# Value-row sums run six value blocks later, first value gather behind the first product of gates and keys

### What does this kernel compute?

```python
u_sel = u[experts]
v_sel = v[experts]
act = jax.nn.gelu(jnp.einsum("nd,nhkd->nhk", xb, u_sel).astype(F32))
coeff = (gates * act).astype(xb.dtype)
return jnp.einsum("nhk,nhkd->nd", coeff, v_sel)
```

### Which lines change?

VectorE adds gathered row p in the turn of block p + 6 instead of block p; the last six adds come after the last block. GpSimd issues the first value gather after the first product of gates and keys of the layer (`c_ready`), where before it waited only for the dot products. Buffers, their number and the wait of gather p for sum p - 8 stay.

```diff
+LAG = 6
...
             def experts(l):
+                def add_got(p):
+
+                    s = p % len(V_GOT)
+                    dve.wait_ge(got_loaded[s], got_count(l, s, 0, p // len(V_GOT) + 1))
+                    if p:
+                        dve.wait_ge(add_done, l * P + p)
+                    dve.scalar_tensor_tensor(out=pg(Y_GOT, 2), in0=pg(V_GOT[s], 2), scalar=coef[:, p:p + 1], in1=pg(Y_GOT, 2), op0=mul, op1=add).then_inc(add_done, 1)
...
-                    s = b % len(V_GOT)
-                    dve.wait_ge(got_loaded[s], got_count(l, s, 0, b // len(V_GOT) + 1))
-                    if b:
-                        dve.wait_ge(add_done, l * P + b)
-                    dve.scalar_tensor_tensor(out=pg(Y_GOT, 2), in0=pg(V_GOT[s], 2), scalar=coef[:, b:b + 1], in1=pg(Y_GOT, 2), op0=mul, op1=add).then_inc(add_done, 1)
+                    if b >= LAG:
+                        add_got(b - LAG)
+                for p in range(NK - LAG, NK):
+                    add_got(p)
...
                 for p in range(P):
+                    if p == 0:
+                        pool.wait_ge(c_ready, l * NK + 1)
                     if p == 5:
                         pool.wait_ge(gate_stored[1], 16 * (N_GRAN // 2) * (l + 1))
```

### Where does the old version spend its time?

One profiled execution on the slowest core, in us unless ns is written; L12 is line 12 of the kernel. 1 busy time (PEld: TensorE's weight loads), 2 busy tenths in 40 slices (PEclk: granted clock), 3 DMA queues, 4 the chain that ended last, 5 costly groups with the idle time before them and its releaser, 6 DMA issues.

```text
span 4343.0 us, 52668 instructions
## 1 busy us (share of the span) xinstructions
PE 3936.1 (91%) x20314; PEld 3425.3 (79%) x20314; DVE 2689.2 (62%) x4394; ACT 1813.0 (42%) x2737; POOL 2023.7 (47%) x1038
## 2 busy tenths in 40 slices
PE   7899768898989998999978997688999899899997
PEld 5578557698989997888856886566999899788886
DVE  3624684248886637887646247822588766388876
ACT  4542443232337753333344424432323577433332
POOL 3333223347775544554233323243588755454551
PEclk9999889999989999999989998899999999999999
DMA  2110101237778879999621101012488788799994
GB/s 100 64 59 11 39 10 68 93 127 270 267 254 290 308 269 364 348 359 361 223 97 63 59 16 39 15 70 95 136 290 285 254 294 308 288 370 351 352 363 153
DMA packets 270792, 844.70 MB, mean 194 GB/s; under 512 B 24880, under 2 KB 90576, under 8 KB 268112
## 3 DMA queue, kind: packets, MB, share of 16 engines
q1 hardware_dynamic: 196816, 572.87, 37.1%
q0 software_dynamic: 73728, 268.47, 17.0%
HBM read 736.39 MB, written 104.86 MB: 194 GB/s over the span
## 4 chain that ended last, share of the span: by engine, by line
PE 65%; DVE 20%; DMA 6%; ACT 4%; POOL 3%; issue 1%; SPq 1%; DVEq 0%; ACTq 0%; POOLq 0%
PE ps L823 24%; PE ps L763 15%; PE ps L491 8%; DVE mid L1244 5%; PE ps L736 4%; PE ps L803 3%; DMA ring<-in_wstream 3%; DVE back L1244 3%; DVE mid L1250 2%; DVE mid L1333 2%; POOL ring_r L1703 1%; PE ps L632 1%; DMA resid<-in_uexp,back 1%; ACT mid L888 1%; ACT back L888 1%
## 5 line engine op out<-in xcount | busy, mean ns | idle before, releaser
L763 PE MATMUL ps<-ring_r 128*128 128x384 f32 (+1 forms) x3712 | 1016.8, 349 | 73.3 <-POOL ring_r L1703 69.7
L763 PEld LDWEIGHTS ps<-ring_r 128*128 128x128 f32 x3712 | 692.6, 192 | 98.6 <-issue 55.3
L1703 POOL TENSOR_TENSOR ring_r<-ring,ring_r 128x1024 fp32r<-128x1024 f32 x232 | 574.6, 2478 | 396.2 <-ACT ring_r L1151 394.5
L823 PE MATMUL ps<-mid_r,back_r 128*128 128x512 f32 x2880 | 663.8, 391 | 23.0 <-DVE back_r L1503 23.0
L823 PEld LDWEIGHTS ps<-mid_r,back_r 128*128 128x128 f32 x2880 | 544.2, 189 | 137.2 <-issue 23.6
L763 PE MATMUL ps<-mid_r,ring_r 128*128 128x384 f32 (+1 forms) x1856 | 642.7, 346 | 0.0
L1675 POOL TENSOR_TENSOR ring_r<-ring,ring_r 128x1024 fp32r<-128x1024 f32 x94 | 250.6, 2669 | 547.1 <-ACT ring_r L898 528.9
L1717 POOL DMA_INDIRECT resid<-in_vexp,back x128 | 255.6, 1997 | 386.5 <-DVE back L1508 384.4
L823 PE MATMUL ps<-ring_r,back_r 128*128 128x512 f32 x1728 | 396.9, 389 | 0.0
L1162 ACT ACTIVATE back<-ps 128x384 f32<-128x384 f32 x256 | 125.8, 491 | 605.3 <-PE ps L763 600.0
L823 PEld LDWEIGHTS ps<-ring_r,back_r 128*128 128x128 f32 x1728 | 324.3, 188 | 67.4
(11 more groups left out here) (243 smaller groups left out, 7142.3 us busy)
## 6 DMA issues: line engine op xcount, KB each, us to landing
ring<-in_wstream SPq DMA_DIRECT2D x326, 512.0 KB, 4.2
mid<-in_vexp SPq DMA_DIRECT2D x160, 512.0 KB, 14.0
back<-in_wstream SPq DMA_DIRECT2D x98, 512.0 KB, 3.6
keys_dram<-back SPq DMA_DIRECT2D x256, 192.0 KB, 5.2
ring<-in_vexp SPq DMA_DIRECT2D x96, 512.0 KB, 8.8
gates_dram<-mid SPq DMA_DIRECT2D x6, 4096.0 KB, 16.6
gates_dram<-back SPq DMA_DIRECT2D x6, 4096.0 KB, 16.1
mid<-keys_dram SPq DMA_DIRECT2D x16, 1536.0 KB, 19.1
```

The source lines that it names most:

```text
L763: ins = pe.matmul(ps[:, n % 2, 0:T - lo_col], w, x_, start=k == 0 and i == 0, stop=k == KC - 1 and i == 2)
L823: ins = pe.matmul(ps[:, 2 + 2 * q + h, :], w, hf(page + h), start=b == 0 and i == 0, stop=b == NK - 1 and i == 2)
L1703: pool.tensor_tensor(hf(u_raw(n), 2), pg(u_raw(n), 2), hf(u_high(n), 2).bitcast(F32), ALU.subtract).then_inc(u_lo, 1)
```

### What were the times without the change?

| | |
|---|---|
| median of 3 (lowest to highest) | 4328.72 us (4327.03 to 4330.51) |
| the profiled execution's own time, and its span | 4344.88 us, 4343.0 us |
| busy share of the span: TensorE matmul, VectorE, ScalarE, GpSimd | 91%, 62%, 42%, 47% |
| granted TensorE clock, mean | 0.947 of full speed |
| value matmuls L823, both layers: first and last start | 1640.5 us, 4308.9 us |
| TensorE idle just before L823, both layers, behind VectorE L1503 | 23.0 us, 2 times |
| gate loads L398, issue to landing: shortest, median, longest | 9.9, 12.8, 17.0 us |
| adds L1508, busy each | 1.28 us |

### Faster or slower?

Change in run time: -0.28%.

With the change the kernel takes 4319.18 us (median of 20; 4305.62 to 4333.4), the kernel before in the same session 4330.34 us (median of 20; 4321.43 to 4343.35). The ratio is 0.9972 (95% interval 0.9961 to 0.9982): 11.2 us between the medians, and by the interval 7.8 to 16.9 us. 4319.18 us lies in the forecast range, 0.8 us inside its slow end, and the gain of 11.2 us is about half of the 21 us forecast.

The account below looks back on a forecast made before the run. The prediction took the values stage as bound by TensorE, so its late start sets the time. An earlier start (8.5 us) plus clock (2 us) made 2 x 10.5 = 21 us, giving 4308 us, range 4300 to 4320.

Parts of the forecast that it names:

- 21 us forecast: Whole kernel: predicted gain of 2 x 10.5 us, as layer 1 shows the same wait as layer 0.
- The time is set by when TensorE begins the value stage: Values stage: once begun, TensorE never waits, 400.00 us busy in 400 us at full clock; it begins late.
- The gate load lands in some 8 us: First gate load: without gathers beside it, lands near 1629.5 us instead of 1638.24 us; TensorE starts 2.3 us later.
- 8.5 us are saved per layer: Start of the values stage: TensorE begins near 1632 us instead of 1640.54 us.
- 11.7 us of traffic: Eight gathers beside the first gate load: 4.2 MB at 355 to 359 GB/s.
- The granted clock stays near full behind the shorter gap: TensorE's start: idle gap shrinks to about 3 us, clock no longer 0.80; up to 2.9 us, 2 counted.
- The traffic in the first 30 us is about that of before: Start of the values stage: six adds left out of the first turns hold back as many later gathers.
- TensorE has no lasting stall: Values stage: moved gathers compete with value blocks 3 to 7 and the second gates and keys, without lasting stall.
- The six adds behind the last block fit: Stage end: six adds of 1.28 us fit, as VectorE had finished at about 2150 us, TensorE at 2165.7 us.

### Why was the prediction right, and where its sum was too large?

The main cause of the gain: eight gathers of value rows, 4.2 MB, no longer share the DMA engines with the gate load that the value stage waits for. That load took 17.0 us before and 8.2 us after in layer 0. TensorE began the stage 18.3 to 19.3 us after the load's issue in four stages of the kernel before (mean 18.8 us), and 10.6 and 11.0 us after it in the changed one: 8.0 us per layer, 16 us in all. With four of the eight gathers put back beside the load it was 14.3 us, in the middle. In one session the kernel with the later sums alone, all eight gathers beside the load, took 4329.35 us, and with four of them moved behind the first product 4320.21 us: 9.1 us, of which the traces show 8.1 us in the two starts.

- The time is set by when TensorE begins the value stage, and the first gate load sets that. Right: in the traces of the result the stage itself lasts 525.1 to 525.4 us in both kernels (524.1 and 525.3 us in a second trace of the kernel before), so a sooner start is a sooner end.
- The gate load lands in some 8 us, and 8.5 us are saved per layer. Right in size: the load took 8.2 us, and the start came 8.7 us sooner in layer 0 and 7.5 us in layer 1, 8.0 us against the mean of two traces of the kernel before. But the 8 us were not worked out. The prediction put the gathers at 11.7 us of traffic, and 17.0 less 11.7 would be 5.3 us; that 8 us came out is in part luck. With the gathers gone the 1.97 MB that were left went at 240 GB/s (1.97 MB in 8.2 us), below the 355 to 359 GB/s that the prediction reckoned with. The Trainium skill, page "DMA: Bandwidth & Descriptors", section "Queues, rings and completion order", says that each DMA engine takes turns between the queue rows that have work, a packet at a time. The profile's count of packets agrees in the later part of the load: in the kernel before, from 1630 to 1636 us, 446 packets of the gathers and 439 of the other queue went through, and from 3773 to 3779 us in layer 1 439 and 440. From 1624 to 1630 us, while gathers were still being issued, it was 345 and 430, not equal; why is not shown. As the gathers' packets are larger (3.6 against 1.8 KB in the mean), they took 58.8% of the engines' time against 31.8% over the whole gate load. That this taking of turns is what makes the load wait is argued from these counts; the runs show that its time grows with the bytes beside it.
- The granted clock stays near full behind the shorter gap, worth 2 us per layer. This step failed in part, and the term was too large. The clock did not stay near full: in layer 0 it fell to half 0.5 us after TensorE's start and was full again 4.0 us after it, in layer 1 it was half for the first 3.1 us, against 5.7 and 5.6 us in the kernel before. The first 54 matmuls took 14.12 and 13.96 us at a mean clock of 0.88 and 0.89, against 12.40 us at full clock and 15.14 and 15.15 us before. That gives back 1.0 and 1.2 us; with a second trace of before, which had 14.10 and 15.25 us, it is 0.9 us in the mean.
- The traffic in the first 30 us is about that of before, and TensorE has no lasting stall. Of the traffic, the sum held and its parts did not: in the first 30 us of the stage 11.6 MB moved, 11.4 MB before, but 5.24 MB of them were gathers, 3.81 MB before. Ten gathers were issued in these 30 us instead of eight, as eight moved in and only six were held back. That TensorE has no stall nearly held. The second group of keys took 28.4 us instead of 23.2 us to land, and TensorE idled 1.02 and 0.83 us ahead of block 8. With the gathers held back three more blocks the keys took 17.8 us and the gap was gone. Clock and gap cancel: the 2 us per layer that I counted on top of the start came out as nothing, and that is the term of the sum that failed.
- The six adds behind the last block fit. Right: they ended 9.2 us ahead of TensorE in layer 0 and 7.0 us in layer 1.
- The sum, 21 us, should have been 16 us by the traces. The medians give 11.2 us, with 7.8 to 16.9 us in the interval, so 16 us is just inside. That the time fell in the range, by 0.8 us, is in part luck too. Whether the other 5 us are scatter or a loss elsewhere stays open: single runs lie up to 22 us apart for the kernel before and 28 us for the changed one in the session of the result, and two traces of the unchanged kernel differ by 18.4 us ahead of the point where the change acts. In the other kernels, too, medians and traces differ by some microseconds, both ways: with half of the gathers moved the starts and value stages were 10.5 us shorter than in the mean of two traces of the kernel before and the median 16.4 us, with the wait alone they were 4.8 us longer and the median 7.9 us. The 26 us between the two profiled spans are no measure of the change for the same reason.

Both halves of the change are needed. With the wait of the first gather alone, each row added in its own block's turn as before, TensorE began as early (10.7 and 11.0 us after the issue), but VectorE waited in its first turn for a row gathered only then, the second keys took 36.1 us, and TensorE idled 2.5 and 6.1 us: ratio 1.0012 (0.9997 to 1.0027), nothing won. With the lag of six blocks alone, the gathers issued as before, the starts stayed at 18.3 to 18.8 us; timed twice, it gave 0.9976 (0.9961 to 0.999) and 0.9991 (0.9973 to 1.0008). The traces show no more than 2.2 us of that, so a small gain of the lag by itself is neither shown nor excluded.

### What carries over to other kernels?

Where a stage waits for one load, look at what else is in the DMA queues between its issue and its landing: prefetches with slack belong behind it. Their bytes over the measured rate are more than what is won: here 11.7 us by that rule and 8.0 us measured per layer, as the load by itself did not fill the DMA engines (240 GB/s against 336 GB/s beside the gathers). Moving them takes their slack away, so their first use has to move back as well, or the next load in line pays. When an effect is smaller than the scatter of the whole kernel, measure from the event ahead of it to the event behind it in the trace, in every layer, and take a second trace of the unchanged kernel.

### What did the runs show of the hardware?

- Two busy DMA queues got about the same number of packets and not the same bytes: 446 and 439 packets, 1.63 and 0.84 MB, from 1630 to 1636 us of the kernel before. Beside 3.93 MB of gathers in larger packets, a load that takes 8.2 us by itself took 17.0 us.
- TensorE's clock behind an idle gap followed the length of the gap only loosely. The first 54 matmuls of the value stage, 12.4 us at full clock, took 13.9 to 14.1 us behind gaps of 2.9 to 3.6 us (four starts), 13.8 and 14.5 us behind 6.9 us, and behind 10.9 to 11.9 us 14.9 to 15.3 us in six of eight starts and 14.0 and 14.1 us in the other two. Behind the same gap of 10.90 us it was 14.10 us once and 15.21 us once. In the mean it is 14.0 us behind the short gaps and 14.9 us behind the long ones. Behind 1.02 us it was 12.49 us, all but full clock.
- The fall of the clock can come after the gap. In the changed kernel's layer 0 the granted clock was still full through a gap of 3.20 us and when TensorE began again, and fell to half, 1.2 GHz, 0.5 us later.
